# Reordering the mixer slot: early transposes, gate projection before outputs, output scaling between the gate scans

## The edit

On TensorE the transposes of `first` move up behind those of `second`, the gate projection `g` moves ahead of the outputs, and the state sums of `first` follow those of `second` directly. ScalarE copies the transposed keys of `first` early, and squares the outputs after the gate's sigmoid and the gate logarithms. VectorE scales the outputs of item t-8 (`end`) between the two directions of the gate scan, multiplies the output gate before the rotation products, runs the two recurrences one after the other, and then makes Qm and the masks. The rotation of a retention item takes one of two sets of buffers. The order of the groups in the three banks follows.

```diff
@@ slot_groups
     if w.second is not None:
         g.append((("t3", l, w.second), "A"))
-    if w.proj is not None:
-        if kind == 0:
-            g.append((("q", l, w.proj), "AD"))
-        elif rope:
-            g += [(("rk", l, w.proj), "D"), (("rq", l, w.proj), "D")]
+    if w.first is not None:
+        g.append((("t2", l, w.first), "A"))
+    if w.proj is not None and kind == 0:
+        g.append((("q", l, w.proj), "AD"))
     if w.out is not None:
         g.append((("g", l, w.out), "AD"))
+    if w.proj is not None and kind == 1 and rope:
+        g += [(("rk", l, w.proj), "D"), (("rq", l, w.proj), "D")]
     if w.second is not None and item(w.second)[0] == 1:
         g.append((("a", l, w.second), "D"))
-    if w.first is not None:
-        g.append((("t2", l, w.first), "A"))
@@ build_program
-        tq, tk = RH[:, 20480:20992], RH[:, 20992:21504]
-        aq, ak, bq, bk = SG[1], QSB[1], LN[0], LN[1]
+        ret_tmp = [(RH[:, 20480:20992], RH[:, 20992:21504], SG[1], QSB[1], LN[0], LN[1]),
+                   (RH[:, 28672:29184], RH[:, 29184:29696], BB[0], BB[1], EP[0], EP[1])]
@@ tensor_program, slot
                 if w.second is not None:
                     transposes(l, w.second, 3)
-                if w.proj is not None:
-                    if kind == 0:
-                        project(hw[:, 0, :, :], hb, ("q", l, j))
-                if w.out is not None:
-                    outputs(l, w.out)
-                if w.proj is not None and kind == 1 and b > 0:
-                    for g, src in (("k", tk), ("q", tq)):
...
-                if w.second is not None:
-                    state_sums(l, w.second, 3)
+                if w.first is not None:
+                    transposes(l, w.first, 2)
+                if w.proj is not None and kind == 0:
+                    project(hw[:, 0, :, :], hb, ("q", l, j))
                 if w.out is not None:
...
                     project(gw[k4], hT[:, :, b4 * TB:(b4 + 1) * TB], ("g", l, w.out))
+                    outputs(l, w.out)
+                if w.proj is not None and kind == 1 and b > 0:
+                    tq, tk = ret_tmp[i % 2][:2]
+                    for g, src in (("k", tk), ("q", tq)):
...
+                if w.second is not None:
+                    state_sums(l, w.second, 3)
+                if w.first is not None:
+                    state_sums(l, w.first, 2)
                 if w.second is not None:
                     scores(l, w.second)
-                if w.first is not None:
-                    transposes(l, w.first, 2)
                 if w.gate is not None and item(w.gate)[1] % 2 == 0:
                     values(l, w.gate)
...
-                if w.first is not None:
-                    state_sums(l, w.first, 2)
@@ scalar_program, slot
                 if w.second is not None:
                     keys_out(l, w.second, 3)
+                if w.first is not None:
+                    keys_out(l, w.first, 2)
...
                 if w.out is not None:
                     p4 = prev_o.get((l, w.out))
-                    aw.wait_ge(s["o"], C("o", (l, w.out)))
-                    if p4 is not None:
-                        aw.wait_ge(s["pj_full"], C("pj_full", ("ss",) + p4))
-                    ac.activation(out=sqh[:, :], in_=pO[:, :], func=AF.Square).then_inc(s["sqh"], 1)
                     pg = full(("g", l, w.out))
...
+                if w.out is not None:
+                    aw.wait_ge(s["o"], C("o", (l, w.out)))
+                    if p4 is not None:
+                        aw.wait_ge(s["pj_full"], C("pj_full", ("ss",) + p4))
+                    ac.activation(out=sqh[:, :], in_=pO[:, :], func=AF.Square).then_inc(s["sqh"], 1)
...
-                if w.first is not None:
-                    keys_out(l, w.first, 2)
@@ vector_program, slot
-                if w.gate is not None and item(w.gate)[0] == 0:
-                    gates(l, w.gate)
+                hgrn_gate = w.gate is not None and item(w.gate)[0] == 0
+                if hgrn_gate:
+                    gates(l, w.gate, 0)
+                if w.end is not None:
+                    end(l, w.end)
+                if hgrn_gate:
+                    gates(l, w.gate, 1)
...
+                if w.out is not None:
+                    pg = full(("g", l, w.out))
+                    vw.wait_ge(s["pj_act"], C("pj_act", ("g", l, w.out)))
+                    ve.tensor_tensor(out=sgg[:, :], in0=pg[:, :], in1=sgg[:, :], op=ALU.mult).then_inc(s["pj_dve"], 1)
+                if w.proj is not None and rope_now:
                     for g, dst in (("rk", bk), ("rq", bq)):
...
                 if w.second is not None:
                     chain(l, w.second, 3)
-                if w.out is not None:
-                    pg = full(("g", l, w.out))
...
-                if w.second is not None:
-                    masks(l, w.second)
+                if w.first is not None:
+                    chain(l, w.first, 2)
                 if w.gate is not None and item(w.gate)[0] == 0:
...
+                if w.second is not None:
+                    masks(l, w.second)
                 if w.gate is not None and item(w.gate)[0] == 1 and item(w.gate)[1] % 2 == 0:
                     centred_values(l, w.gate)
-                if w.first is not None:
-                    chain(l, w.first, 2)
```

More of the change, by code:

```diff
@@ L782, in slot @@
                     transposes(l, w.second, 3)
-                if w.proj is not None:
-                    if kind == 0:
-                        project(hw[:, 0, :, :], hb, ("q", l, j))
-                if w.out is not None:
-                    outputs(l, w.out)
-                if w.proj is not None and kind == 1 and b > 0:
-                    for g, src in (("k", tk), ("q", tq)):
-                            pw.wait_ge(s["pj_act"], C("pj_act", (g, l, j)))
-                            po = wait_bank(("r" + g, l, j))
-                            pe.matmul(po[:, :], lhsT=rmat[:, :], rhs=src, start=True, stop=True).then_inc(s["pj_full"], 1)
-                if w.second is not None:
-                    state_sums(l, w.second, 3)
+                if w.first is not None:
+                    transposes(l, w.first, 2)
+                if w.proj is not None and kind == 0:
+                    project(hw[:, 0, :, :], hb, ("q", l, j))
                 if w.out is not None:
@@ L799, in slot @@
                     project(gw[k4], hT[:, :, b4 * TB:(b4 + 1) * TB], ("g", l, w.out))
+                    outputs(l, w.out)
+                if w.proj is not None and kind == 1 and b > 0:
+                    tq, tk = ret_tmp[i % 2][:2]
+                    for g, src in (("k", tk), ("q", tq)):
+                        pw.wait_ge(s["pj_act"], C("pj_act", (g, l, j)))
+                        po = wait_bank(("r" + g, l, j))
+                        pe.matmul(po[:, :], lhsT=rmat[:, :], rhs=src, start=True, stop=True).then_inc(s["pj_full"], 1)
+                if w.second is not None:
+                    state_sums(l, w.second, 3)
+                if w.first is not None:
+                    state_sums(l, w.first, 2)
                 if w.second is not None:
                     scores(l, w.second)
-                if w.first is not None:
-                    transposes(l, w.first, 2)
                 if w.gate is not None and item(w.gate)[1] % 2 == 0:
@@ L997, in slot @@
                     else:
-                        if t % 5 == 0:
+                        tq, tk = ret_tmp[i % 2][:2]
+                        if i == 0:
                             aw.wait_ge(s["k"], C("k", (l, j - 1, 1)))
-                        elif ORDER1[l][i - 1] > 0:
-                            aw.wait_ge(s["pj_full"], C("pj_full", ("rq", l, j - 1)))
+                        elif i == 1:
+                            aw.wait_ge(s["Qm"], C("Qm", (l, j - 2, 1)))
+                            aw.wait_ge(s["Km"], C("Km", (l, j - 2, 1)))
                         else:
-                            aw.wait_ge(s["qr"], C("qr", (l, j - 1)))
+                            aw.wait_ge(s["qr"], C("qr", (l, j - 2)))
                         for g, tmp in (("q", tq), ("k", tk)):
@@ L1294, in decay_sums, with gates @@
                                  op=ALU.add).then_inc(s["ga%d" % stage], 1)
-            def gates(l, j):
+            def gates(l, j, d):
                 kind, h, i = item(j)
                 b = ORDER1[l][i]
[L1300 to L1321, removed]
@@ new lines, in gates @@
+                lnf, bb = (LN[d], BB[d]) if d == 0 else (rev(LN[d]), rev(BB[d]))
+                k = (l, j, d)
+                vw.wait_ge(s["ln"], C("ln", k))
+                if (l, j) in prev_hgrn:
+                    vw.wait_ge(s["Km"], C("Km", prev_hgrn[(l, j)] + (d,)))
+                ve.tensor_tensor_scan(out=bb, data0=cs(C_M64, 512), data1=lnf, initial=0.0, op0=ALU.mult,
+                                      op1=ALU.add).then_inc(s["scan"], 1)
+                vw.wait_ge(s["scan"], C("scan", k))
@@ new lines, in gates @@
```

(46 more changed lines are left out.)

## The program it belongs to

```python
proj = h @ p["w_in"]
qa, zf, zb, ia, ga, qb, kb, vb, gb = jnp.split(proj, IN_OFFSETS, axis=-1)
lg_f, k_f = hgrn_gate(zf, p["lb"][0])          # log gates and keys, forward
lg_b, k_b = hgrn_gate(zb, p["lb"][1])          # the same, backward
o_a, S_a = bidirectional_scan(silu(qa), k_f, k_b, ia, lg_f, lg_b, s0_h)
o_a = head_norm(o_a, p["hgrn_norm"], center=False) * silu(ga)
qh, kh = rope_2d(qb, *pos), rope_2d(kb * DK_B ** -0.5, *pos)   # latent tokens only
o_b, S_b = bidirectional_scan(qh, kh, kh, vb, gam_f, gam_b, s0_r)
o_b = head_norm(o_b, p["ret_norm"], center=True) * silu(gb)
x = x + g_m * (jnp.concatenate([o_a, o_b], -1) @ p["w_out"])
# chunk_scan, per chunk of the sequence:
#   A = masked scores of q and k;  o = A v + (q * exp(bcum)) S
#   S = exp(b_last) * S + (k * exp(b_last - bcum))^T v
```

## The kernel as it stood

| | |
|---|---|
| time, median of 3 | 3352.24 us (3348.24 to 3617.05) |
| profiled execution, time | 3357.41 us |
| its span on the slowest core | 3356.4 us |
| busy in the span: TensorE, VectorE, ScalarE, GpSimd | 75%, 47%, 38%, 25% |
| 84 to 1000 us: TensorE, VectorE busy; granted clock | 582 us, 614 us; 0.83 |
| 1850 to 2550 us: TensorE, VectorE busy; granted clock | 464 us, 477 us; 0.81 |
| 2550 to 3356 us: TensorE, VectorE busy; granted clock | 704 us, 210 us; 0.92 |

### One profiled run, no edit

One profiled execution on the slowest core, in us unless ns is written; L12 is line 12 of the kernel. 1 busy time (PEld: TensorE's weight loads), 2 busy tenths in 40 slices (PEclk: granted clock), 3 DMA queues, 4 the chain that ended last, 5 costly groups with the idle time before them and its releaser, 6 DMA issues.

```text
span 3356.4 us, 46467 instructions; the slowest of 8 cores (3306.6 to 3356.4 us)
## 1 busy us (share of the span) xinstructions
PE 2506.8 (75%) x14453; PEld 1269.3 (38%) x14712; DVE 1585.5 (47%) x2950; ACT 1289.1 (38%) x2046; POOL 838.5 (25%) x789
## 2 busy tenths in 40 slices
PE   1467566675657799899986756767565779999997
PEld 0235234352333344344434523435233334444443
DVE  1477676676742222232218767666664222223221
ACT  4644445445443222232235444544444322213221
POOL 0154545545430000000005454543543000000000
PEclk9889788897868899999998977878777889999997
DMA  7464353352323555556534223223212355555553
GB/s 155 93 113 80 63 101 77 77 101 62 69 78 107 179 183 160 176 157 196 163 117 83 50 49 68 51 60 61 45 35 74 112 176 190 157 184 156 179 166 100
DMA packets 132286, 377.60 MB, mean 113 GB/s; under 512 B 11728, under 2 KB 34512, under 8 KB 130128
## 3 DMA queue, kind: packets, MB, share of 16 engines
q1 hardware_dynamic: 111168, 291.78, 27.6%
q0 software_dynamic: 20880, 82.85, 14.9%
HBM read 421.76 MB, written 74.45 MB: 148 GB/s over the span
## 4 chain that ended last, share of the span: by engine, by line
PE 56%; DVE 16%; issue 10%; ACT 9%; DMA 6%; POOL 1%; DVEq 1%; SPq 1%; ACTq 0%; another core or an unknown queue 0%; POOLq 0%
PE pj L630 45%; DVE u_s L1243 4%; PE pj L658 3%; DVE rh_s L1306 3%; DVE rh_s L1312 2%; DVE mid_s L1310 2%; PE pO L760 2%; DMA rr_s<-xT 1%; PE pA L644 1%; PE pO L749 1%; DVE och_s L1337 1%; ACT rh_s L1029 1%; DMA rh_s<-w_up_b 1%; ACT rh_s L1038 1%; ACT hT_s L922 1%
## 5 line engine op out<-in xcount | busy, mean ns | idle before, releaser
L630 PE MATMUL pj<-hT_s,rh_s 128*128 128x512 bf16 x3450 | 782.2, 387 | 67.1 <-DMA rh_s<-w_up_b 34.0
L630 PEld LDWEIGHTS pj<-hT_s,rh_s 128*128 128x128 bf16 x3520 | 349.3, 99 | 497.3 <-issue 108.2
L1487 DVE TENSOR_TENSOR rh_s<-pj,u_s 128x512 bf16<-128x512 f32 x220 | 152.2, 692 | 629.5 <-PE pj L630 548.5
L630 PE MATMUL pj<-rh_s 128*128 128x512 bf16 x1727 | 398.5, 385 | 3.6 <-DVE rh_s L1487 1.9
L1131 ACT ACTIVATE u_s<-pj 128x512 f32<-128x512 f32 x220 | 130.8, 594 | 514.0 <-PE pj L630 508.0
L630 PE MATMUL pj<-hT_s,hw_s 128*128 128x512 bf16 x932 | 257.8, 432 | 42.1 <-ACT rh_s L996 23.8
L1243 DVE SCALAR_TENSOR_TENSOR u_s<-u_s,g_s,pP 128x128 f32<-128x128 f32 x624 | 216.3, 347 | 87.1 <-PE pP L693 23.0
L630 PEld LDWEIGHTS pj<-rh_s 128*128 128x128 bf16 x1760 | 173.4, 99 | 215.6 <-issue 29.7
L630 PE MATMUL pj<-hT_s,gw_s 128*128 128x512 bf16 x595 | 195.7, 481 | 7.5 <-issue 7.0
L1411 DVE SCALAR_TENSOR_TENSOR rr_s<-pj,small_s,rr_s 128x512 f32<-128x512 f32 x96 | 72.1, 751 | 267.5 <-PE pj L630 258.9
L630 PE MATMUL pj<-hT_s,rr_s 128*128 128x512 bf16 x618 | 177.1, 444 | 22.5 <-DVE small_s L1167 17.6
(11 more groups left out here) (165 smaller groups left out, 3986.5 us busy)
## 6 DMA issues: line engine op xcount, KB each, us to landing
rh_s<-w_up_b SPq DMA_DIRECT2D x220, 512.0 KB, 3.7
rh_s<-w_down_b SPq DMA_DIRECT2D x80, 704.0 KB, 4.1
w_up_b<-w_up POOLq DMA_DIRECT2D x44, 512.0 KB, 7.7
tn_s<-ada_w POOLq DMA_DIRECT2D x40, 512.0 KB, 5.9
rh_s<-w_out_b SPq DMA_DIRECT2D x40, 512.0 KB, 4.2
rr_s<-xT SPq DMA_DIRECT2D x8, 2048.0 KB, 11.4
ro_s<-rope SPq DMA_DIRECT2D x32, 512.0 KB, 5.3
w_down_b<-w_down POOLq DMA_DIRECT2D x16, 704.0 KB, 9.1
```

Of the source, the lines that this page charges most:

```text
L630: i = pe.matmul(po[:, :], lhsT=w[:, kc, :], rhs=src[:, kc, :], start=(kc == 0), stop=(kc == nk - 1))
L1487: ve.tensor_tensor(out=act[:, j, :], in0=pu[:, :], in1=gate[j % 2], op=ALU.mult).then_inc(s["pj_dve"], 1)
```

## A guess before measuring

The prediction took TensorE's waits in the two mixer stages, serial with the feed-forward stages, as what the change acts on; -150 - 90 + 120 = -120 us gave 3235 us, range 3130 to 3350.

## On the chip

New time over old: 1.0378, so slower.

The changed kernel takes 3477.68 us (median of three executions) against 3348.24 and 3352.24 us before: a ratio of 1.0378 with a 95% interval of 1.0328 to 1.0428. It is slower by some 125 us, and all eight cores are slower.

A forecast was written before the change was run, and what follows sets the result against it.

The forecast's parts named there:

- The output bank: Mixer stages: TensorE's output products wait 197.3 us for VectorE to free their bank; most of it goes, counted as 150 us.
- eight gate products: TensorE, mixer slots: 8 x 0.488 = 3.9 us of work put ahead of the outputs, filling their wait for the bank.
- The early transposes: State sums in both layers: most of the wait for transposed keys goes, 43.9 us in one form; counted as 90 us.
- The recurrence wait: TensorE between the two state sums: 3.51 us for eight links, half for four; at most 212 us, counted as 120 us.
- The rival: Mixer stages: recurrence wait paid in full, late masks hold the score bank; about 3425 us; slower by over 2% had chance 0.12.

## Review

### Why the prediction was wrong

The forecast was 3235 us, faster; the kernel went the other way, to 3478 us, a ratio of 1.038. The main cause: the change puts TensorE's state sums of the first direction directly behind those of the second, in the same buffer, and VectorE's two recurrences likewise, so that TensorE stands idle through a recurrence in every slot that has both. The state sums' idle time rose from 155 to 361 us on the slowest cores (from 140 on core 7), 357 us of it ended by the recurrence. With the sums and the recurrence of the first direction put back to the slot's end and all else kept, the kernel took 3268 and 3275 us, 2.4% less than the kernel before.

- **The output bank: right, and larger than counted.** The forecast took 150 us off for output products that no longer wait for VectorE's scaling. Their idle time fell by 216 us, from 227 to 11 us. With only the gate products ahead of the outputs, the scaling between the gate scans and what that order needs put into the old kernel, it took 3263 us, a ratio of 0.973, so it is a real gain of 90 us. One reading on the way was off: eight gate products were put at 8 x 0.488 = 3.9 us, but matmuls overlap, and by the busy time of 86.6 us for 257 of them eight take 2.7 us.
- **The early transposes: the wait goes, the time does not.** The forecast took off 90 us. The wait of the sums for transposed keys, 140 us before on core 7, all but vanished, to 4 us. But with the sums and the recurrence put back, the kernel with early transposes (3268 and 3275 us) is no faster than the one with late transposes and the same outputs (3263 us). The transposes themselves now wait 83 us, 61 us of it for VectorE's rotation products that must empty a bank, where they waited 10 us before: much of the wait moved.
- **The recurrence wait: the term that failed.** The forecast priced it by the links alone, 3.5 us for eight and about half for four, so 212 us at most, and counted 120 us, since "half of it falls where TensorE would have waited for VectorE anyhow". Measured were 40 waits of 5.7 us and 32 of 4.0 us, 357 us. The wait is not the recurrence alone but all that VectorE has in front of it: of one wait of 4.33 us the eight links filled 3.5 us, and the output gate's multiplication and two memsets came ahead. With the early transposes, sums and recurrences of the change in the old kernel, where that multiplication stays behind the recurrences, the waits were 4.6 and 2.2 us, and the kernel took 3577 us, 6.6% more than before. Nor did half of it fall away elsewhere: on core 7 other waits (values, squares, rotation) fell by 84 us, but those of the transposes, the modulation products and the gate products rose by 169 us.
- **TensorE had work for that time.** In the old order the gate products, the scores and the values stood between the two sets of sums, and the recurrence ran behind them. In the new one the gate products are spent earlier and the scores and values stand behind the second sums. Before, no sums waited for the recurrence at all.
- **Terms that the forecast left at nothing add the rest.** On core 7, which became 137 us slower, the gain at the output bank (218 us) and the loss at the sums (221 us) cancel. What remains is 73 us for the transposes, 60 us for the modulation products, 36 us for the gate products and 47 us by which TensorE's busy time grew (46 us in the values products; its other groups about cancel), less the 84 us of smaller gains. In the records these are the pieces of the loss; no run tells them apart one by one.
- **The rival was named, and its weight was too low.** The sentence on the other side gave the recurrence wait in full plus masks that hold a bank, and 3425 us. The first half is what happened, and cost more. The second half alone is not the cause: with VectorE's masks moved ahead of the first direction's recurrence and TensorE's sums left together the ratio was 1.040, as with the change. VectorE's order counts after the sums are apart: with these moved behind the values, and VectorE's order kept, the kernel took 3398 us, and 3271 us with both moved.

The Trainium skill, "PSUM — Partial Sum Buffer", section "PSUM bank collisions raise a hardware error", has writes and reads of PSUM kept apart by bank and partition quadrant, not by address. By that rule the later sums could not follow the recurrence chunk by chunk within a bank either; no run here tried it. The buffer `pP` is twice the size of the one bank `pO`, and neighbouring chunks lie in different halves, so the recurrence reads both halves until its last two links.

### What to carry to other kernels

Before two producers of one buffer are put next to each other, look at what stood between them: it was what hid the consumer. The price of the new wait is the consumer's whole queue up to the release, not the one operation that releases, and it must not be set off against a wait that the same change takes away. And when a change has several parts, price them by pipeline phase; here one kind of slot gained 2.1 us and another lost 5.1 us.

### What the runs showed of the hardware

After waits of a few microseconds TensorE also had a lower clock here. This is the table of stretches of the changed kernel around a wait of 3.12 us, which ended at 2286.14 us: busy times of each engine with their instructions in brackets, granted clock, DMA share, GB/s.

```profile
2281.00:2286.00 5.00, 2.02 (x22) 1.27 (x19) 3.75 (x10) 3.84 (x6) 2.78 (x3) 0.91 0.54 117
2286.00:2293.00 7.00, 6.86 (x45) 5.20 (x46) 5.62 (x14) 3.19 (x7) 5.58 (x5) 0.58 0.00 0
2293.00:2301.00 8.00, 6.95 (x38) 3.25 (x37) 6.03 (x8) 6.48 (x12) 5.84 (x5) 1.00 0.46 78
```

TensorE was busy 2.02 of 5 us, and in the next 7 us, though busy nearly all the time, it had a granted clock of 0.58, mostly the lower of its two levels (1.2 of 2.4 GHz); then it had 1.00. The 32 values products in the middle stretch took 6.01 us, against 3.65 us for a group of the same kind in the kernel before, which ran at a granted clock of 1.00:

```profile
2287.09 6.01 PE L658 MATMUL pj<-hvw_s,hT_s 128*128 128x256 bf16 x32
```

```profile
2188.10 3.65 PE L658 MATMUL pj<-hvw_s,hT_s 128*128 128x256 bf16 x32 [1.24 <-DVE sgg_s L1368]
```

It was no single case: on core 7, of the 40 such groups 33 ran at a granted clock of 1.00 throughout before the change, and 6 after it. Their busy time grew by 46 us. Over the whole kernel the mean clock was 0.880 before, 0.860 after the change and 0.893 with the sums apart, each on its slowest core. The Trainium skill, "TensorE: Matmul & The Clock Gate", section "A second HAM failure mode: psum-queue depth-cycling", tells of a kernel whose clock swings between its two levels because TensorE idles briefly between groups of matmuls; the stretches above agree with it.
